# Gate and up weights in runs of 8 KB, and half of each expert's down weights as plain fp32 products

### What is the reference?

```python
# hier_moe: a group of 4 experts per token, then 2 experts inside it
h = rms_norm(x, norm_w).reshape(-1, D)                  # 256 x 2048
...
for e in range(N_EXPERTS):                              # 16
    a = jax.nn.silu(h @ w_gate[e]) * (h @ w_up[e])      # 2048 x 512 each
    y = y + combine[:, e:e + 1] * (a @ w_down[e]).astype(jnp.float32)   # 512 x 2048
return x + y.reshape(B, S, D).astype(x.dtype)
```

### Which lines change?

Two edits. (1) A gate or up block was two chunks of 256 rows, each partition taking two neighbouring rows of each (two runs of 4 KB); now it is one chunk of 512 rows, each partition taking four neighbouring rows (one run of 8 KB). The order of the model's channels in the gathered tokens and in the norm's gain changes with it. (2) Of the four row blocks of an expert's down weights, blocks 2 and 3 are now multiplied in plain fp32, and 0 and 1 are split; before, only block 3 was plain. An expert has 20 split units instead of 22, a pass 80 instead of 88, and the schedules of ScalarE and VectorE are numbered anew. Within a half of the down product the order is now split, plain, plain, split. The diff, cut:

```diff
@@ -80,7 +80,7 @@
 
 def split_units(order, j):
 
-    return 1 if order[j // 4][1] == "d" and j % 2 else 2
+    return 0 if order[j // 4][1] == "d" and j % 2 else 2
 
 
 def units_before(order, j):
@@ -211,10 +211,10 @@
             return cat[:, at:at + n]
 
         def x_part_block(part, t, n):
-            return x_part(part, t, 4 * n, 512).rearrange("p (c r s) -> p c r s", c=2, r=2)
+            return x_part(part, t, 4 * n, 512).rearrange("p (r s) -> p r s", r=4)
 
         def x_block(t, n):
-            return x_sb[:, t, n * 512:(n + 1) * 512].rearrange("p (c s r) -> p c r s", c=2, r=2)
+            return x_sb[:, t, n * 512:(n + 1) * 512].rearrange("p (s r) -> p r s", r=4)
 
         sort_pick = split_hi[:, SPLITS - 1, 0:NT * 2 * P].rearrange("p (t s) -> p t s", t=NT)
 
@@ -291,7 +291,7 @@
         slots = [cat[:, b * D:(b + 1) * D].rearrange("p (k m) -> p k m", m=P) for b in range(2)]
         slot_parts = [[cat[:, b * D:(b + 1) * D].rearrange("p (k h s) -> p h k s", h=2, s=SLOTS)[:, h] for h in range(2)]
                       for b in range(2)]
-        actT = [cat_cut(2 * D + i * HALF, 3, P) for i in range(2)]
+        actT = [cat_cut(2 * D + i * HALF, 2, P) for i in range(2)]
         low_rows = cat[:, 3 * D:3 * D + 512]
         y_last = xn[:, 2 * D - HALF:2 * D]
         y = [cat[:, (2 + i) * D:(3 + i) * D] for i in range(2)]
@@ -311,7 +311,7 @@
         hT32, _ = cut(0, KC, SEQ)
         gated, o3 = cut(0, 512)
         act, o3 = cut(o3, 512)
-        actT32, o3 = cut(o3, 2, P)
+        actT32, o3 = cut(o3, 4, P)
         counts, o3 = cut(o3, 112)
         pick_comb, o3 = cut(o3, NT, P + EPG + 1)
         pick, comb_now = pick_comb[:, :, 0:P], pick_comb[:, :, P:]
@@ -551,8 +551,8 @@
                 half, pair = (j % 4) // 2, j % 2
                 w = a[name][l].rearrange("e (k p) n -> p e k n", k=rows)
                 return w[:, bass.ds(g * EPG + e, 1), 2 * pair:2 * pair + 2, half * HALF:(half + 1) * HALF]
-            w = a[name][l].rearrange("e (c p r) n -> p e c (r n)", p=P, r=2)
-            return w[:, bass.ds(g * EPG + e, 1), 2 * (j % 4):2 * (j % 4) + 2, :]
+            w = a[name][l].rearrange("e (c p r) n -> p e c (r n)", p=P, r=4)
+            return w[:, bass.ds(g * EPG + e, 1), j % 4:j % 4 + 1, :]
 
         def unit_at(p, u):
 
@@ -660,7 +660,8 @@
                     sp.dma_start(dst, src).then_inc(mixer_in[s], 16)
 
             def load_moe(l, g, order, j, at):
-                dst = ring[:, moe_slot(l, at):moe_slot(l, at) + 1, :].rearrange("p s (k n) -> p s k n", k=2)
+                pieces = 2 if order[j // 4][1] == "d" else 1
+                dst = ring[:, moe_slot(l, at):moe_slot(l, at) + 1, :].rearrange("p s (k n) -> p s k n", k=pieces)
                 sp.dma_start(dst, moe_source(l, g, order, j)) \
                     .then_inc(moe[l]["in"][moe_slot(l, at)], 16)
 
@@ -1078,8 +1079,8 @@
 
                         act.wait_ge(m["actT_done"], p * EPG + (e + 1))
                         rows = ps[:, BANK_T, :].rearrange("p (k s) -> p k s", k=FC)
-                        copy(actT[e % 2][0], rows[:, 0:3, :]).then_inc(m["actT_hi"], 1)
-                        copy(actT32[:, e % 2, :], rows[:, 3, :]).then_inc(m["actT_hi"], 1)
+                        copy(actT[e % 2][0], rows[:, 0:2, :]).then_inc(m["actT_hi"], 1)
+                        copy(actT32[:, 2 * (e % 2):2 * (e % 2) + 2, :], rows[:, 2:4, :]).then_inc(m["actT_hi"], 1)
 
                     if not first_pass:
                         split(p, 0, 1)
@@ -1126,66 +1127,65 @@
                     turned(0)
                     act.wait_ge(m["misc_done"], p * 2 + 2)
                     copy(pickT[:], ps[:, BANK_P, 0:NT * P].rearrange("p (t s) -> p t s", t=NT)).then_inc(m["misc_out"], 1)
-                    split(p, 18, 21)
+                    split(p, 18, 20)
                     wait_used(act, l, p, 16)
                     lower_rows(p, 1, "g")
-                    split(p, 21, 23)
+                    split(p, 20, 21)
                     silu(p, 1)
...
@@ -1788,7 +1788,7 @@
 
                     def turned_lo(e):
                         dve.wait_ge(m["actT_hi"], p * (2 * EPG) + (2 * e + 2))
-                        low(actT[e % 2][1], ps[:, BANK_T, 0:3 * P].rearrange("p (k s) -> p k s", k=3), actT[e % 2][0]) \
+                        low(actT[e % 2][1], ps[:, BANK_T, 0:2 * P].rearrange("p (k s) -> p k s", k=2), actT[e % 2][0]) \
                             .then_inc(m["actT_out"], 1)
 
                     if first_pass:
@@ -1826,54 +1826,52 @@
                         add_y(p - 1, 3)
                     split(p, 17, 18)
                     turned_lo(0)
-                    split(p, 18, 24)
+                    split(p, 18, 22)
+                    split(p, 22, 24)
+                    slots_lo(p, 2)
                     split(p, 24, 26)
-                    slots_lo(p, 2)
+                    if not last_pass:
+                        window_rows(p + 1)
                     split(p, 26, 28)
                     if not last_pass:
-                        window_rows(p + 1)
-                    split(p, 28, 30)
-                    if not last_pass:
                         dve.wait_ge(m["misc_done"], p * 2 + 2)
-                        dve.wait_ge(m["lo"], unit_at(p, 30))
+                        dve.wait_ge(m["lo"], unit_at(p, 28))
                         pick_tokens(p + 1)
-                    split(p, 30, 36)
-                    times_up(1, 36)
-                    split(p, 36, 40)
+                    split(p, 28, 34)
+                    times_up(1, 34)
+                    split(p, 34, 38)
...
@@ -2399,19 +2397,19 @@
                             if e == 0 and not first_pass:
                                 pe.wait_ge(m["x_moved"], p * 4 + (2 * half - 1))
                             banks = [ps[:, BANK_Y + 2 * half + n, :] for n in range(2)]
-                            for k in (0, 1, 3, 2):
-                                if k == 3:
+                            for i, k in enumerate((0, 2, 3, 1)):
+                                between(4 * half + i)
+                                if k >= 2:
                                     j = 4 * order.index((e, "d")) + 2 * half + 1
                                     wait_landed(pe, l, p, j)
-                                    w = raw_half(moe_slot(l, j), 1).rearrange("p (n c) -> p n c", n=2)
+                                    w = raw_half(moe_slot(l, j), k - 2).rearrange("p (n c) -> p n c", n=2)
                                     for n in range(2):
-                                        mm(banks[n], actT32[:, e % 2, :], w[:, n, :], start=False, stop=False)
+                                        mm(banks[n], actT32[:, 2 * (e % 2) + k - 2, :], w[:, n, :], start=False, stop=False)
                                     continue
-                                between(3 * half + k)
                                 w = weights(2, 512)
                                 for n in range(2):
                                     last = product(banks[n], pick_parts(actT[e % 2], ALL, k), pick_parts(w, ALL, n),
-                                                   e == 0 and k == 0, e == EPG - 1 and k == 2)
+                                                   e == 0 and k == 0, e == EPG - 1 and k == 1)
                                 last.then_inc(m["used"], 1)
 
                     def beside_up0(q):
@@ -2456,11 +2454,11 @@
                     project(1, "g", beside_gate1)
                     if first_pass:
                         pe.wait_ge(sorted_out, 8 * l + 8)
-                    down(0, MID, lambda n: fold(p, 1, "g") if n == 2 else None)
+                    down(0, MID, lambda n: fold(p, 1, "g") if n == 3 else None)
                     project(1, "u")
                     pe.wait_ge(m["misc_out"], p * 2 + 2)
...
```

More of the change, by code:

```diff
@@ L640, in small_loads @@
                             .then_inc(router_in, 16)
-                    sp.dma_start(gain_perm[:, l, :].rearrange("p (c r) -> p c r", r=2),
-                                 a["ffn_norm"][l].rearrange("(c p r) -> p c r", p=P, r=2)).then_inc(router_in, 16)
+                    sp.dma_start(gain_perm[:, l, :].rearrange("p (c r) -> p c r", r=4),
+                                 a["ffn_norm"][l].rearrange("(c p r) -> p c r", p=P, r=4)).then_inc(router_in, 16)
             for b, parts in enumerate(mixer_blocks):
@@ L1128, in one_pass @@
                     copy(pickT[:], ps[:, BANK_P, 0:NT * P].rearrange("p (t s) -> p t s", t=NT)).then_inc(m["misc_out"], 1)
-                    split(p, 18, 21)
+                    split(p, 18, 20)
                     wait_used(act, l, p, 16)
                     lower_rows(p, 1, "g")
-                    split(p, 21, 23)
+                    split(p, 20, 21)
                     silu(p, 1)
-                    split(p, 23, 26)
+                    split(p, 21, 24)
                     slots_hi(p, 2)
-                    split(p, 26, 36)
@@ L1137, in one_pass @@
```

(107 more changed lines are left out.)

### What does the profiler show before the change?

The page is one execution under the profiler, slowest core; times in us unless marked ns, Lnnn a source line. Parts: engine busy times, 40 slices in busy tenths (PEclk is TensorE's granted clock), DMA queues, the critical chain, the costliest instruction groups (busy, mean ns, idle before and its releaser), DMA issues.

```text
span 1491.2 us, 20662 instructions
## 1 busy us (share of the span) xinstructions
PE 1402.9 (94%) x6622; PEld 1091.4 (73%) x6622; DVE 1308.1 (88%) x1707; ACT 1024.0 (69%) x1361; POOL 14.5 (1%) x29
## 2 busy tenths in 40 slices
PE   8999999999899999999999999989999999999998
PEld 8998797577677776776777767667677777677775
DVE  4798989964899999999999977689999999999995
ACT  5443434153787878887887866488887787888783
POOL 0000000000000000000000000000000000000000
PEclk9999999999899999999999999989999999999999
DMA  8965543444499999999999994269999999999995
GB/s 212 362 235 169 170 124 104 140 169 174 160 341 410 410 403 389 407 409 386 409 410 364 409 403 154 85 249 372 409 409 379 403 409 409 394 410 391 393 409 204
DMA packets 159755, 471.53 MB, mean 316 GB/s; under 512 B 20922, under 2 KB 40844, under 8 KB 159284
## 3 DMA queue, kind: packets, MB, share of 16 engines
q1 hardware_dynamic: 158148, 466.85, 82.5%
q10 hardware_dynamic: 1520, 3.59, 0.7%
HBM read 468.30 MB, written 4.21 MB: 317 GB/s over the span
## 4 chain that ended last, share of the span: by engine, by line
PE 45%; DVE 28%; DMA 10%; issue 9%; ACT 5%; DVEq 1%; SPq 0%; ACTq 0%; POOL 0%
DVE ring_lo L1246 19%; PE ps L1997 8%; PE ps L1999 7%; PE ps L1998 7%; DMA ring<-in_w_up 6%; PE ps L2374 4%; PE ps L2375 4%; PE ps L2408 4%; PE ps L2079 3%; ACT split_hi L777 3%; DMA ring<-in_w_down 3%; DVE cat L1246 2%; DMA ring<-in_w_gate 1%; DVE x_sb L1768 1%; PE ps L2305 1%
## 5 line engine op out<-in xcount | busy, mean ns | idle before, releaser
L1246 DVE TENSOR_TENSOR ring_lo<-ring,split_hi 128x1024 fp32r<-128x1024 f32 x796 | 925.6, 1211 | 73.8 <-ACT split_hi L777 72.2
L777 ACT ACTIVATE split_hi<-ring 128x1024 fp32r<-128x1024 f32 x796 | 789.1, 1050 | 95.8 <-DMA ring<-in_w_down 31.9
L2374 PE MATMUL ps<-split_hi,cat 128*128 128x512 f32 x1024 | 412.5, 403 | 10.0 <-DVE ring_lo L1246 9.8
L2375 PE MATMUL ps<-ring_lo,cat 128*128 128x512 f32 x1024 | 404.0, 395 | 0.0
L1997 PE MATMUL ps<-split_hi,cat 128*128 128x512 f32 (+1 forms) x592 | 250.0, 422 | 37.5 <-DVE cat L1246 35.8
L2374 PEld LDWEIGHTS ps<-split_hi,cat 128*128 128x128 f32 x1024 | 194.7, 190 | 70.3 <-DVE ring_lo L1246 28.1
L1999 PE MATMUL ps<-split_hi,cat 128*128 128x512 f32 (+1 forms) x592 | 230.5, 389 | 0.0
L1998 PE MATMUL ps<-ring_lo,cat 128*128 128x512 f32 (+1 forms) x592 | 230.2, 389 | 0.0
L2375 PEld LDWEIGHTS ps<-ring_lo,cat 128*128 128x128 f32 x1024 | 195.0, 190 | 38.3
L1997 PEld LDWEIGHTS ps<-split_hi,cat 128*128 128x128 f32 x592 | 111.7, 189 | 88.3 <-DVE ring_lo L1246 46.6
L1998 PEld LDWEIGHTS ps<-ring_lo,cat 128*128 128x128 f32 x592 | 112.0, 189 | 27.5 <-issue 8.1
(11 more groups left out here) (238 smaller groups left out, 1041.1 us busy)
## 6 DMA issues: line engine op xcount, KB each, us to landing
ring<-in_w_gate SPq DMA_DIRECT2D x128, 1024.0 KB, 8.8
ring<-in_w_up SPq DMA_DIRECT2D x128, 1024.0 KB, 11.8
ring<-in_w_down SPq DMA_DIRECT2D x128, 1024.0 KB, 10.4
ring<-in_w_in_e SPq DMA_DIRECT2D x16, 1024.0 KB, 6.3
ring<-in_w_out_e SPq DMA_DIRECT2D x16, 1024.0 KB, 5.1
ring<-in_w_in_e SPq DMA_DIRECT2D x30, 512.0 KB, 5.2
ring<-in_pool_w_o SPq DMA_DIRECT2D x4, 1024.0 KB, 11.7
ring<-in_w_in_e SPq DMA_DIRECT2D x12, 256.0 KB, 6.5
```

What stands on the lines that cost most here:

```text
L777: return nc.scalar.activation(out, in_, ACT.Copy, scale=scale)
L1246: return tt(dst, full, hi.bitcast(F32), ALU.subtract)
L2374: mm(ps[:, bank, :], tokens, hi[:, k, :], start=q == 0 and k == 0, stop=False)
L2375: last = mm(ps[:, bank, :], tokens, lo[:, k, :], start=False, stop=q == 7 and k == 1)
```

### How fast was the old version?

| What | Value |
| --- | --- |
| Time, median of 3 runs | 1499.3 us (1497.8 to 1500.8) |
| The profiled execution | 1492.99 us |
| Its span, first to last instruction | 1491.2 us |
| Granted TensorE clock, mean | 0.985 |
| Busy: PE / DVE / ACT | 94% / 88% / 69% |
| Moved by DMA | 471.53 MB, mean 316 GB/s |
| Blocks of gate, of up, of down weights | 128 each, 1024 KB |

### Did it help?

Change in run time: +1.0%.

The changed kernel takes 1514.35 us (median of four runs, 1511.72 to 1517.39) against 1498.55 us for the kernel before on the same chip (four runs); the ratio is 1.0101, with a 95% interval of 1.0078 to 1.0124. It became slower by 1.0%. The profiled executions have spans of 1509.9 and 1491.2 us.

A forecast was written before the change was run, and what follows sets the result against it. The prediction took transfers to bound the expert passes, then TensorE at 121 us. It expected 123 us a pass, 2.7 us less in seven to eight passes, 20 us in all: 1479 us, 1462 to 1500 in eight cases of ten.

The forecast's parts named there:

- The transfer queue sets the pace before the change: Through both expert layers the queue is full at 408 GB/s; a pass's 50.33 MB need 123 us, the pass takes 125.7.
- Less VectorE work closes the dips, up to 2.6 us a pass: Expert passes: eight fewer split units save 9.7 us of VectorE, closing most transfer dips, worth at most 2.6 us a pass.
- Longer runs raise the rate: Gate and up loads: 8 KB runs may take a 1 MiB block from 2.56 to 2.45 us, a pass to 119.4.
- TensorE then becomes the limit, at 121 us a pass: Expert passes: eight more plain row blocks cost about 2.7 us; TensorE's work grows from some 118 to 121 us.
- The way in which the prediction saw itself fail: Down-product heads: if TensorE's waits are fixed latencies, 2.7 us count in all eight passes, about 1518 us; slower had 0.11.

### Why was the prediction wrong?

The forecast was 1479 us, 20 us less than before; the changed kernel took 1514.35 us, 15.8 us more than the 1498.55 us of the kernel before. The main cause: the change gives the ring's slots of the down weights back later and in pairs, so the queue of transfers runs dry behind the first down product of a pass of four experts. Before, a half of the down weights was two blocks, and the first was free after its own two row blocks (twelve matmuls of 0.23 us, 2.8 us); in the change the first block holds the first and the last product of the half, with both plain ones between, so that it is free only with the second, after 6.2 us (2 x 1.38 + 2 x 1.72). From the last load of up weights to the first load of gate weights, which go into these slots, 8.5 instead of 4.9 us then passed, and the transfers fell to 205 GB/s over 5 us, where the kernel before kept 335 or more in the four stretches of 5 us of that part of the pass. Against the 365 GB/s that it had at those same 5 us this is 0.8 MB, or 2 us of a queue at 409 GB/s (an estimate from these figures); the pass grew by 2.2 us, the three others like it by 3.1 to 4.3. In the first 25 us of all four, where the first down product lies, the lowest 5 us stay below 200 GB/s, in the kernel before above 280.

Delaying that one release in the kernel before, with nothing else changed, took 1515.76 us (ratio 1.0112), as much as the whole change (1514.35 us, 1.0101); and the whole change with its products spread evenly over the blocks, so that each comes free by itself (the even release), took 1494.32 us (0.9957), with the same matmuls, splits and bytes. The runs of 8 KB without the second plain row block took 1493.52 us (0.9965), which is the same within the intervals: once its release was even, the second plain row block neither cost nor brought anything that shows.

Point by point:

- *The transfer queue sets the pace before the change.* Held up in part. 2.7 us of matmuls added at the up projections of each pass left the time where it was (ratio 0.9993). With 13.8 us of plain matmuls a pass left out of the changed kernel, its four inner passes (those between the first and the last pass of a layer) still took 123.4 to 124.8 us with the queue full. But a higher transfer rate by itself, from the runs of 8 KB, brought 5 us where some 15 were expected if the rate alone set the pace. The Trainium skill (DMA: Bandwidth & Descriptors, Bandwidth) lists 425 GB/s for a 16 MB load issued from GpSimd on one core while the other core of the pair is idle. Here loads of 1 MiB, issued by SyncE one behind the other, come near it with runs of 8 KB: 422 GB/s over 4 us. The queue can only be full if slots come free in time, and of this the prediction had no term. That is the step that failed: the prediction counted what each engine does, and not when a block goes back to the ring. The waits of the issuing queue in the kernel before all ended with a matmul that frees a slot (50.6 us on the projections and 46.4 us on the down products in a pass of 125.7), which no sum of the prediction used. The new order of the products (split, plain, plain, split) was in the diff, and so was the number of split units by which a block is counted as used, so that a block with none is released with the block ahead of it.
- *Less VectorE work closes the dips, up to 2.6 us a pass.* Wrong. VectorE lost 72.7 us of splits over the run and gained 93.8 us of idle time before them. The dips got deeper, as they were now made by the queue waiting for slots. Even with the release put right, the inner passes took 125.0 to 125.2 us, against 124.5 to 125.7 before; VectorE's 64 splits less, with TensorE's added work beside them, did not shorten the passes, and no run relieves VectorE alone. The trace of the kernel before had not shown the dips to be VectorE's either: where the queue was full (470 to 480 us) VectorE was busy for 10.00 us of ten, in the dip (570 to 580 us) for 9.79.
- *Longer runs raise the rate.* Right as to the rate (422 against 408 GB/s where the queue is left alone, 3%), and too large as a sum. By themselves the runs of 8 KB took the time from 1499.66 to 1493.52 us, a ratio of 0.9965, about 5 us. The prediction's 2.45 us a block, against 2.56, was drawn from a stretch of the mixer that it called runs of 2 KB; by the trace 1019 of the packets there were of 1 KB, beside 1322 of 2 KB. It would have made a pass 119.4 us; in the profiled execution an inner pass took 125.1 us, and its queue still had sixteen waits of up to 5.4 us on the down products.
- *TensorE then becomes the limit, at 121 us a pass.* Its work was sized well: counts times the median distance of successive starts give 117.5 us before and 120.5 after. But it was not what made the change slower. The version with the even release has 120.1 us of it and is faster than the kernel before.
- *The way in which the prediction saw itself fail* came out near the measured time (1518 against 1514 us) by luck, as its mechanism does not hold. It had TensorE's added 2.7 us count in full in all eight passes, because its waits at the head of each down product are fixed; by its own terms that is 1499.3 + 8 x 2.7 = 1521 us, and not 1518. Some of those waits hardly moved: at the first head of a pass 1.9 us before, 1.7 after. But they are not fixed: all four heads of a pass together waited 5.5 us before, 4.9 in the changed kernel and 4.0 with the even release, which has the same added work, and 2.7 us a pass of matmuls added at the up projections cost no time.

How such a queue waits is stated by the Trainium skill (DMA: Bandwidth & Descriptors, Anatomy of one DMA — SWDGE (gpsimd) path): the DMA engines do not wait for semaphores, the issuing sequencer does, before dispatch. The rows of SyncE's queue agree: in the changed kernel it had eight waits on the down product of up to 9.1 us a pass, with the even release sixteen of up to 5.1 us, and at 560 to 565 us the 16 DMA engines were busy for 0.61 of the time in the one and 0.93 in the other.

What stays open: what holds the inner passes at 125 us once the release is even, between the transfer rate, the ring's eight slots and TensorE's 120 us with its waits. No run takes these apart. The version with fewer plain matmuls releases earlier as well, and cannot tell. Open is also where in the run the 5 us of the runs of 8 KB lie, and why the queue runs dry behind the first down product of a pass and not behind the other three, where the first gate load is late as well (7.4 to 9.7 us after the last up load, 4.2 to 5.9 before).

### What carries over to other kernels?

In a kernel whose weights stream through a ring, ask of every reordering when each slot is given back, beside what each engine does: the queue's own waits (how many, how long the longest) show it at a glance. A consumer that takes two blocks interleaved frees both at the end of the second; laying out the blocks so that each is used up by itself took no matmul, split or byte more here and was worth 20 us (1514.35 to 1494.32 us). And before a busy engine is relieved, look at what it waits for: VectorE was busy for 88% of the span, and with 64 splits taken off it its idle time before them rose by more than they had taken (93.8 against 72.7 us).

### What was not expected of the hardware?

A packet of 8 KB is little cheaper than two of 4 KB. In one inner pass of the changed kernel (553.59 to 681.47 us), the median packet of 8 KB took 309 ns and that of 4 KB 159 ns, by the trace's packet records: 3% less per byte. And it was not faster over a whole pass: 394 GB/s in the changed kernel, against 401 in the kernel before, and 401 also with the runs of 8 KB alone, as the queue waited for slots in between.
